# Squares made while x lands and summed down to one row, cached pages dealt one and two per step, V pages of even number multiplied by ScalarE

## The chip, the cores and the metric

The kernel is one program on all eight cores of a Trainium2 chip; each core has its own inputs and its own share of the tokens, and no core waits for another. The metric is the device time in microseconds of the slowest core. Engines are named as in the profile: PE (TensorE, matmuls), DVE (VectorE), ACT (ScalarE), POOL (GpSimd) and SP (SyncE, which here only issues loads).

## What is computed

One step of a hybrid decoder layer, for a prompt of 512 tokens and eight samples of one new token each. Cut to what matters here:

```python
u = _rmsnorm(h, g_mix)                       # x * rsqrt(mean(x*x) + eps) * g
q, k, v, z, xbc, dt = split(u @ w_in)        # 2048 -> 5648 columns
# prompt: causal differential attention over k, v, and a Mamba-2 mixer over xbc, dt, gated by z
# sample: scores of its q against 2048 cached keys in 16 pages of 128, found by a page table
s_p = einsum('bqhcd,bkhcd->bhcqk', q, k_past) * scale + bias
w = softmax(s_p ++ s_n)[:, :, 0] - lam * softmax(s_p ++ s_n)[:, :, 1]
o = einsum('bhqk,bkhd->bqhd', w[..., :p], v_past) + w_new * v_new
h = h + concat(attn, ssm) @ w_out
h = h + square(relu(rmsnorm(h) @ w_up)) @ w_down
h = h + rmsnorm(p @ w_ple) * sigmoid(h @ w_ple_gate)
```

## The kernel before, in words

**Tiling.** Weights come in 209 units of 128 x 2048 numbers (1 MB). SP loads each into a raw slot, ACT copies it rounded to the matmul's format (wh, `split_hi`, line 526), DVE writes what the rounding left (wl = raw - wh, `split_lo`, line 815), and PE multiplies: wh with both parts of the activations, then wl with the first part. x itself is split the same way into uhl. A "full" unit (X, B, K, V: 128 output features for all 516 token columns) takes 64 matmuls with wh and 32 with wl (line 1350); an "owned" unit (Q, Z, C and the whole second half) is computed for the core's own 65 tokens, 8 and 4 matmuls (lines 1410, 1414). DVE reads a full unit out of PSUM, multiplied by the row factor rstd (line 894), into xr (X, B, V) or kt (K).

**Steps.** `ORDER` is a list of steps, the same for every engine: X and Q/Z units in turn (steps 0 to 15), C and B (16 to 19), K units from step `S_K` = 20 and V units from `S_V` = 36, each in two steps (K or V, then Klo or Vlo, in which the wl matmuls run), then from `S_TWO` = 52 the second part: PLE, OUT, UP, DN and GT units. At each step ACT and DVE first bring the splits up to `AHEAD[s]` (`hi_upto`, `lo_upto`), then do `side(s)`, the work placed at that step by comparisons of s; PE does its unit, then its own `side(s)`. Engines run through their lists in order and wait for each other by semaphores, so the list order on ACT and DVE decides what stands behind a wait. In the second part PE does `side(s)` before the unit.

**The start.** ACT makes uhl from x as its five chunks land, splits the first two units (X0, X1) in halves between, and then squares x in four passes (line 560) into two buffers; DVE adds them up to `part`, four rows of 516 columns (lines 837, 842); PE sums the four over the partitions with a matrix of ones (line 1341, eight matmuls of full precision, which the profile shows as 16 records). ACT takes the root, DVE the reciprocal (line 845), and only then can DVE read X0. PE's order is X0 and X1, Q0, the sum of squares, Q1, Q2, Q3, X2.

**Pages.** The sample's 16 K pages and 16 V pages (128 x 1024) go through four buffers. POOL gathers them with indirect DMAs (`gather`, line 1272): page p + 3 when page p - 1 has been used. POOL multiplies the even K pages by the query (line 1294), DVE the odd ones (line 1032), and DVE reduces all (line 1033), two pages at each of eight steps from `S_K` + 7. After the softmax over the pages (from step `S_V`, lines 1037 to 1077) POOL multiplies the odd V pages by the weights ws (line 1307) and DVE adds them (line 1086); the even ones DVE multiplies and adds head by head (line 1094), one and two pages at a step in turn from `S_V` + 5.

**Prompt attention.** For head h PE makes scores (line 1644), DVE adds the distance term and finds the maximum (lines 1129 to 1132), ACT takes the exponential (line 695), DVE makes the row factors rmat (line 1136), PE turns the weights (line 1634), ACT copies them to wt (line 702) and PE multiplies by V (line 1613); first at steps 35 and 37.

**Slots.** In the first part four raw slots serve in turn, and SP loads a unit when PE has finished the one four before it. From PLE on ten slots serve, which come free as PE finishes V4 to V7.

Of the kernel before, what the change touches and what calls it, by code (L numbers as in the profile page):

```python
# [36 lines left out]
ALU = mybir.AluOpType  # L37
# [102 lines left out]
AHEAD = [n + (1 if k in ("QZ", "C", "K", "V") or (k, t) == ("Vlo", 6) else 2) for n, (k, t) in zip(UNITS_BY, ORDER)]  # L140

# [51 lines left out]
def build(nc, d, d_out):  # L193
    with ExitStack() as ctx:
# [191 lines left out]
        k_in, v_in = sems("k_page_landed", 4), sems("v_page_landed", 4)  # L386
        k_mul, k_red, v_used = sem("k_page_multiplied"), sem("k_page_reduced"), sem("v_page_used")
# [124 lines left out]
        def _(act):  # L512
# [31 lines left out]
            for c, tiles in enumerate(X_CHUNKS):  # L544
# [3 lines left out]
                if c in (0, 2):  # L548
                    split_hi(0, c // 2)
                    split_hi(1, c // 2)  # L550
# [15 lines left out]
            hi_upto(7)  # L566
            def small_work():
# [8 lines left out]
            def side(s):  # L576
# [99 lines left out]
                if s == S_V + 3:  # L676
# [21 lines left out]
                if 0 <= h < NH and not odd:  # L698
# [107 lines left out]
        def _(dve):  # L806
# [21 lines left out]
            for k in range(KT):  # L828
# [3 lines left out]
                if k in (1, 7):  # L832
                    split_lo(0, k // 7)
                    split_lo(1, k // 7)
            emitted[0] = 2
            dve.wait_ge(x_sq, 2)
            tt(part, sqs[0], sqs[1], ALU.add).then_inc(x_red, 1)
# [9 lines left out]
            lo_upto(7)  # L847
# [988 lines left out]
```

## Time and profile before

| | us |
|---|---|
| three runs | 969.72, 971.27, 1002.27; median 971.27 |
| profiled execution, its own time | 975.1 |
| its span, on the slowest core (core 2) | 973.5 |
| spans of the eight cores | 965.5 to 973.5 |
| PE busy | 910.3 (94%) |
| DVE busy | 712.2 (73%) |
| ACT busy | 510.9 (52%) |
| POOL busy | 117.2 (12%) |
| DMA moved | 242.30 MB, 249 GB/s over the span |

Busy shares are means over stages with different limits; the windows by stage tell more. Matmuls overlap, so a busy PE need not be at its peak. A row of a timeline has its start, its length, the engine, the line of the kernel, the operation, output <- inputs, shapes and count, and in brackets how long the engine had been idle before it and what ended that. PEclk is the granted clock of TensorE as a share of the full one.

### The profile page before, as it was taken

What the parts mean: (1) busy time and instruction counts of PE and PEld (TensorE: products, weight loads), DVE (VectorE), ACT (ScalarE), POOL (GpSimd) and SP (SyncE); (2) the same over time, 40 slices, a digit from 0 to 9 for tenths busy, and PEclk for the clock granted to TensorE, in tenths of its full rate; (3) what the DMA queues carried; (4) which work ended last, traced back from release to release, by engine and by line L of the source; (5) the groups of instructions that cost most, each with busy time, mean ns of one, the idle gap of its engine ahead of it and who ended that gap; (6) DMA issues with size and microseconds to landing.
All of it is one profiled execution on the core that took longest, in us unless ns stands there. A gap on an engine that the chain in (4) does not pass through costs nothing.

```text
span 973.5 us, 14609 instructions; the slowest of 8 cores (965.5 to 973.5 us)
## 1 busy us (share of the span) xinstructions
PE 910.3 (94%) x5329; PEld 666.5 (68%) x5329; DVE 712.2 (73%) x629; ACT 510.9 (52%) x452; POOL 117.2 (12%) x111
## 2 busy tenths in 40 slices
PE   5898999999999979999999999999999999999996
PEld 5776898899799969999655655555454545454454
DVE  4766655566458975787699998887777777777774
ACT  4635543334121223222777877776765666665673
POOL 0010000023226720442000030000000000000000
PEclk9899999999999979999999999999999999999998
DMA  8744664543357643669899999999999999999980
GB/s 266 257 132 128 195 195 136 168 130 68 91 169 215 193 154 61 211 196 291 277 333 343 337 337 342 344 340 334 334 345 342 339 339 341 341 342 335 339 288 26
DMA packets 42021, 242.30 MB, mean 249 GB/s; under 512 B 9184, under 2 KB 9696, under 8 KB 15584
## 3 DMA queue, kind: packets, MB, share of 16 engines
q1 hardware_dynamic: 31104, 220.46, 69.4%
q0 software_dynamic: 4608, 16.78, 5.6%
q10 hardware_dynamic: 6240, 4.13, 1.8%
q8 instruction: 44, 0.72, 0.3%
q14 instruction: 25, 0.20, 0.1%
HBM read 239.19 MB, written 2.17 MB: 248 GB/s over the span
## 4 chain that ended last, share of the span: by engine, by line
PE 51%; DMA 25%; DVE 11%; issue 7%; ACT 4%; POOL 1%; SPq 1%; ACTq 0%; DVEq 0%; POOLq 0%
DMA raw<-in_w 21%; PE ps L1350 19%; PE ps L1410 16%; PE ps L1414 9%; DVE wl L815 4%; ACT wh L526 3%; DMA xt<-in_x 2%; DMA page<-in_cache_k,pidx 2%; DVE vsum L1094 1%; PE ps L1464 1%; PE ps L1703 1%; PE ps L1634 1%; PE ps L1341 1%; PE ps L1644 1%; PE ps L1613 1%
## 5 line engine op out<-in xcount | busy, mean ns | idle before, releaser
L815 DVE TENSOR_TENSOR wl<-raw,wh 128x2048 fp32r<-128x2048 f32 (+1 forms) x209 | 482.1, 2316 | 117.6 <-ACT wh L526 116.1
L526 ACT ACTIVATE wh<-raw 128x2048 fp32r<-128x2048 f32 (+1 forms) x209 | 392.0, 1887 | 120.1 <-DMA raw<-in_w 109.7
L1350 PE MATMUL ps<-uhl,wh 128*128 128x258 f32 x1600 | 205.9, 290 | 17.9 <-ACT wh L526 11.4
L1350 PEld LDWEIGHTS ps<-uhl,wh 128*128 128x128 f32 x1600 | 199.7, 194 | 24.8 <-issue 24.2
L1410 PE MATMUL ps<-wh,u 128*65 128x512 f32 x640 | 162.9, 396 | 1.2 <-DVE u L1195 0.7
L1410 PEld LDWEIGHTS ps<-wh,u 128*65 128x65 f32 x640 | 84.8, 136 | 59.5 <-issue 4.5
L1350 PE MATMUL ps<-uhl,wl 128*128 128x258 f32 x800 | 101.1, 284 | 0.0
L1410 PE MATMUL ps<-wh,hid 128*65 128x512 f32 x384 | 96.8, 394 | 1.8 <-ACT wh L526 1.6
L1350 PEld LDWEIGHTS ps<-uhl,wl 128*128 128x128 f32 x800 | 97.7, 189 | 0.5 <-issue 0.5
L1414 PE MATMUL ps<-wl,u 128*65 128x512 f32 x320 | 88.1, 397 | 3.4 <-DVE wl L815 3.4
L1410 PEld LDWEIGHTS ps<-wh,hid 128*65 128x65 f32 x384 | 50.9, 135 | 41.0 <-issue 7.3
L1414 PEld LDWEIGHTS ps<-wl,u 128*65 128x65 f32 x320 | 42.6, 137 | 37.8 <-issue 10.1
L1410 PE MATMUL ps<-wh,mix 128*65 128x512 f32 x256 | 64.9, 395 | 0.0
L1414 PE MATMUL ps<-wl,hid 128*65 128x512 f32 x192 | 53.0, 397 | 6.9 <-DVE wl L815 6.5
L1410 PEld LDWEIGHTS ps<-wh,mix 128*65 128x65 f32 x256 | 33.8, 136 | 22.9 <-issue 1.0
L1323 POOL TENSOR_TENSOR et<-et,ry 128x396 f32<-128x396 f32 x1 | 1.0, 952 | 392.3 <-DVE ry L1207 392.3
L1414 PEld LDWEIGHTS ps<-wl,hid 128*65 128x65 f32 x192 | 23.5, 135 | 33.7 <-issue 22.1
L1410 PE MATMUL ps<-wh,uhl 128*65 128x512 f32 (+1 forms) x160 | 38.3, 385 | 3.4 <-ACT wh L526 3.4
L590 ACT ACTIVATE cs<-xr,vec 128x512 f32<-128x512 f32 x10 | 8.2, 817 | 58.5 <-DVE xr L894 45.1
L1414 PE MATMUL ps<-wl,mix 128*65 128x512 f32 x128 | 35.0, 395 | 1.5 <-DVE wl L815 1.5
L749 ACT ACTIVATE tok<-ps 65x512 f32<-65x512 f32 x32 | 18.5, 586 | 26.8 <-PE ps L1414 24.5
L1410 PEld LDWEIGHTS ps<-wh,uhl 128*65 128x65 f32 (+1 forms) x160 | 21.4, 140 | 15.0 <-issue 4.6
(310 smaller groups left out, 742.6 us busy)
## 6 DMA issues: line engine op xcount, KB each, us to landing
raw<-in_w SPq DMA_DIRECT2D x203, 1024.0 KB, 23.3
xt<-in_x SPq DMA_DIRECT2D x3, 1032.0 KB, 17.4
raw<-in_w SPq DMA_DIRECT2D x6, 512.0 KB, 15.2
xt<-in_x SPq DMA_DIRECT2D x2, 516.0 KB, 6.8
tab<-in_tables ACTq DMA_DIRECT2D x1, 651.0 KB, 7.4
ht<-in_x ACTq DMA_DIRECT2D x1, 528.0 KB, 9.4
st<-in_state ACTq DMA_DIRECT2D x1, 512.0 KB, 5.0
out_ssm_p<-xdd ACTq DMA_DIRECT2D x1, 512.0 KB, 2.8
```

The costliest lines, as they stand in the source:

```text
L526: A(wh[HSLOT[w]][:, part_], raw[SLOT[w]][:, part_], ACT.Copy).then_inc(hi_done, 1)
L749: A(tok[g % 2][OWNED], ps[OWNED, g % 4], ACT.Copy).then_inc(tok_cp, 1)
L815: tt(wl[SLOT[w]][:, part_], raw[SLOT[w]][:, part_], wh[HSLOT[w]][:, part_].bitcast(F32), ALU.subtract).then_inc(lo_done, 1)
L1094: ins = stt(vsum[:, cols], page[p % 4][:, cols], ws[:, p, h:h + 1], vsum[:, cols], ALU.mult, ALU.add)
L1341: last = mm(ps[:, 4 + i, 0:TH], ones, part[:, c, i * TH:(i + 1) * TH], start=c == 0, stop=c == 3)
L1350: last = mm(ps[:, bank_pair(f) + i, 0:TH], block_of(w, k, lo), uhl[:, k, part_, i * TH:(i + 1) * TH], start=k == 0 and not lo and part_ == ...
L1410: mm(acc, stationary_of(rows[q], part_), moving_of(q, False), start=first and q == 0 and part_ == 0, stop=False)
L1414: last = mm(acc, stationary_of(rows[q], 0), moving_of(q, True), start=False, stop=final and q == len(rows) - 1)
L1464: last = mm(ps[0:m, b + i, 0:TH], wdthl[:, k, 0:m], uhl[:, k, x, i * TH:(i + 1) * TH], start=k == 0 and x == 0, stop=k == KT - 1 and x == 1)
L1613: last = mm(ps[:, 6, o0:o0 + OWN], vtok[:, c, h * P:(h + 1) * P], wt[h % 2][:, c], start=c == 0, stop=c == 3)
L1634: last = mm(ps[:, 6, c * OWN:(c + 1) * OWN], sco[h % 2][:, c * P:(c + 1) * P], rmat[h % 2], start=True, stop=True)
L1644: mm(ps[:, 4], qbl[h % 2], kt[:, h, 0:SEQ], start=True, stop=True).then_inc(a_mm, 1)
```

## The change

Four things are done. The squares of the first half of x are made between the chunks' arrivals, and their sum is added on DVE between two first splits; two more DVE additions bring `part` down from four rows of 516 columns to one, so that PE sums with two matmuls, and PE now does Q1 ahead of that. Splits are issued in another order: at step 1 and 3 further ahead on both engines, and at Klo and Vlo steps DVE makes one fewer before it reads PSUM. K pages are dealt to DVE one and two per step over eleven steps, which takes them to `S_V` + 1; the softmax over the pages starts at `S_M` = `S_V` + 2 and so two steps later. V pages: ACT multiplies the even ones in place, 8 activations of 128 columns each (steps `S_V` + 6 to `S_V` + 14), POOL the odd ones as before, and DVE only adds whole pages, one step after ACT. ACT's copy vo at Vlo steps moves behind the copy of wt.

```diff
+AHEAD_LO = [n - (k == "Klo" or k == "Vlo" and t < 6) for n, (k, t) in zip(AHEAD, ORDER)]
...
-        V_PAGES, START = [], 0
-        while START < PAGES:
-            V_PAGES.append(range(START, min(START + 1 + len(V_PAGES) % 2, PAGES)))
-            START = V_PAGES[-1].stop
+        K_PAGES, V_PAGES = [], []
+        for counts, pages in (([1, 2] * 5 + [1], K_PAGES), ([1, 2, 2, 2, 2, 2, 1, 2, 2], V_PAGES)):
+            for n in counts:
+                start_ = pages[-1].stop if pages else 0
+                pages.append(range(start_, start_ + n))
+        S_M = S_V + 2
...
@@ ScalarE
+                if c in (1, 2):
+                    A(sqs[c - 1], xt[:, 4 * c - 4:4 * c], ACT.Square).then_inc(x_sq, 1)
...
-            for c in range(4):
-                if c >= 2:
-                    act.wait_ge(x_red, 1)
+            act.wait_ge(x_red, 1)
+            for c in (2, 3):
                 A(sqs[c % 2], xt[:, 4 * c:4 * c + 4], ACT.Square).then_inc(x_sq, 1)
-                if c % 2:
-                    hi_upto(3 + c // 2)
             hi_upto(5)
...
-                elif kind == "Vlo":
-                    wait_read(act, FULL[("V", t)])
-                    A(vo[:, t], xr[t % 2][:, 3 + PREV:3 + PREV + N], ACT.Copy).then_inc(v_own, 1)
...
                     A(wt[h % 2], ps[:, 6, 0:4 * OWN].rearrange("p (c n) -> p c n", c=4), ACT.Copy).then_inc(b_cp, 1)
+                if kind == "Vlo":
+                    wait_read(act, FULL[("V", t)])
+                    A(vo[:, t], xr[t % 2][:, 3 + PREV:3 + PREV + N], ACT.Copy).then_inc(v_own, 1)
...
+                if S_V + 6 <= s < S_V + 6 + len(V_PAGES):
+                    for p in V_PAGES[s - S_V - 6]:
+                        if p % 2 == 0:
+                            act.wait_ge(w_ready, 1)
+                            act.wait_ge(v_in[p % 4], 16 * (p // 4 + 1))
+                            for h in range(NH):
+                                cols = slice(h * P, (h + 1) * P)
+                                ins = A(page[p % 4][:, cols], page[p % 4][:, cols], ACT.Copy, scale=ws[:, p, h:h + 1])
+                            ins.then_inc(v_mul_act, 1)
...
-                    hi_upto(AHEAD[s] + (3 if s == 1 else 0))
+                    hi_upto(AHEAD[s] + {1: 3, 3: 1}.get(s, 0))
...
@@ VectorE
+                if k == 7:
+                    dve.wait_ge(x_sq, 2)
+                    tt(part, sqs[0], sqs[1], ALU.add).then_inc(x_red, 1)
...
-            lo_upto(3)
             for c in range(2, 4):
                 dve.wait_ge(x_sq, c + 1)
                 dve.wait_ge(x_red, c - 1)
                 tt(part, part, sqs[c % 2], ALU.add).then_inc(x_red, 1)
+            lo_upto(4)
+            for n in (2, 1):
+                dve.wait_ge(x_red, 5 - n)
+                tt(part[:, 0:n], part[:, 0:n], part[:, n:2 * n], ALU.add).then_inc(x_red, 1)
             lo_upto(5)
...
-            lo_upto(7)
+            lo_upto(6)
...
-                if S_K + 7 <= s < S_K + 15:
-                    for p in range(2 * (s - S_K - 7), 2 * (s - S_K - 7) + 2):
+                if S_K + 7 <= s < S_K + 7 + len(K_PAGES):
+                    for p in K_PAGES[s - S_K - 7]:
...
-                if s == S_V:
+                if s == S_M:
                     dve.wait_ge(k_red, PAGES)
...
+                        tt(vsum, page[0] if p == 1 else vsum, page[p % 4], ALU.add).then_inc(v_used, 2 if p == 1 else 1)
...
-                    lo_upto(AHEAD[s])
+                    lo_upto(AHEAD_LO[s] + {1: 3, 3: 1}.get(s, 0))
...
@@ TensorE
-                pe.wait_ge(x_red, 3)
+                pe.wait_ge(x_red, 5)
                 for i in range(2):
-                    for c in range(4):
-                        last = mm(ps[:, 4 + i, 0:TH], ones, part[:, c, i * TH:(i + 1) * TH], start=c == 0, stop=c == 3)
+                    last = mm(ps[:, 4 + i, 0:TH], ones, part[:, 0, i * TH:(i + 1) * TH], start=True, stop=True)
...
                     own_unit(STEP_UNITS[1][0])
+                    own_unit(STEP_UNITS[1][1])
                     sum_of_squares()
-                    own_unit(STEP_UNITS[1][1])
```

DVE at the start, from the first sum of squares on: before, and then with the change (up to the last subtraction before the reading of X0, which comes next). wl is the subtraction of a unit, its number and wh's the buffers; xr is the reading of X0.

```order
L830 SCALAR_TENSOR_TENSOR uhl<-xt,gmix,uhl 128x516 x8
L837 TENSOR_TENSOR part<-sqx,sqx_121 128x2064
L815 TENSOR_TENSOR wl_56<-raw_46,wh_66 128x2048
L842 TENSOR_TENSOR part<-part,sqx 128x2064
L842 TENSOR_TENSOR part<-part,sqx_121 128x2064
L815 TENSOR_TENSOR wl_57<-raw_47,wh_64 128x2048
L815 TENSOR_TENSOR wl_54<-raw_44,wh_65 128x2048
L845 RECIPROCAL rstd<-rstd 128x516
L815 TENSOR_TENSOR wl_55<-raw_45,wh_66 128x2048
L815 TENSOR_TENSOR wl_56<-raw_46,wh_64 128x2048
L894 TENSOR_TENSOR xr_95<-ps,rstd 128x516
```

```order
L853 TENSOR_TENSOR part<-sqx,sqx_121 128x2064
L832 TENSOR_TENSOR wl_55<-raw_45,wh_65 128x1024
L847 SCALAR_TENSOR_TENSOR uhl<-xt,gmix,uhl 128x516 x8
L860 TENSOR_TENSOR part<-part,sqx 128x2064
L860 TENSOR_TENSOR part<-part,sqx_121 128x2064
L832 TENSOR_TENSOR wl_56<-raw_46,wh_66 128x2048
L832 TENSOR_TENSOR wl_57<-raw_47,wh_64 128x2048
L864 TENSOR_TENSOR part<-part 128x1032
L864 TENSOR_TENSOR part<-part 128x516
L832 TENSOR_TENSOR wl_54<-raw_44,wh_65 128x2048
L867 RECIPROCAL rstd<-rstd 128x516
L832 TENSOR_TENSOR wl_55<-raw_45,wh_66 128x2048
```

The first sum of squares moved up ahead of the last half subtraction of X1, both other additions stand before any further subtraction, two halving additions are new, and one subtraction fewer stands between the reciprocal and the reading of X0.

DVE in the K steps, from the reading of K6 to the one of K7 and the sample's own product: before, and then with the change. kt is the reading of a K unit, page the product with the query, sc the reduction.

```order
L894 TENSOR_TENSOR kt<-ps,rstd 128x516
L1033 TENSOR_REDUCE sc<-page_86 128x16
L1032 TENSOR_TENSOR page_87<-page_87,qbc 128x1024
L1033 TENSOR_REDUCE sc<-page_87 128x16
L1033 TENSOR_REDUCE sc<-page_88 128x16
L1032 TENSOR_TENSOR page_85<-page_85,qbc 128x1024
L1033 TENSOR_REDUCE sc<-page_85 128x16
L815 TENSOR_TENSOR wl_55<-raw_45,wh_65 128x2048
L894 TENSOR_TENSOR kt<-ps,rstd 128x516
L1041 TENSOR_TENSOR pr<-qt,kt 128x8
```

```order
L916 TENSOR_TENSOR kt<-ps,rstd 128x516
L1054 TENSOR_TENSOR page_87<-page_87,qbc 128x1024
L1055 TENSOR_REDUCE sc<-page_87 128x16
L832 TENSOR_TENSOR wl_54<-raw_44,wh_64 128x2048
L1055 TENSOR_REDUCE sc<-page_88 128x16
L1054 TENSOR_TENSOR page_85<-page_85,qbc 128x1024
L1055 TENSOR_REDUCE sc<-page_85 128x16
L916 TENSOR_TENSOR kt<-ps,rstd 128x516
L1055 TENSOR_REDUCE sc<-page_86 128x16
L1063 TENSOR_TENSOR pr<-qt,kt 128x8
```

Before, the subtraction of the next unit stood right ahead of each reading and four pages lay between two readings; now the reading has only pages ahead of it and three pages lie between two.

ACT in the V steps, from an exponential to the next: before, and then with the change (page is a product of a V page, 8 activations).

```order
L695 ACTIVATE sco_103,asum<-sco_103,anm 128x512
L702 ACTIVATE wt_148<-ps 128x256
L706 ACTIVATE vtok<-ps 128x4x128
L526 ACTIVATE wh_65<-raw_47 128x2048
L594 ACTIVATE vo<-xr_96 128x66
L691 ACTIVATE qbl_151<-qt 64x64 x2
L695 ACTIVATE sco_102,asum<-sco_102,anm 128x512
```

```order
L699 ACTIVATE sco_103,asum<-sco_103,anm 128x512
L706 ACTIVATE wt_148<-ps 128x256
L709 ACTIVATE vo<-xr_95 128x66
L723 ACTIVATE page_87<-page_87,ws 128x128 x8
L713 ACTIVATE vtok<-ps 128x4x128
L723 ACTIVATE page_85<-page_85,ws 128x128 x8
L531 ACTIVATE wh_65<-raw_47 128x2048
L695 ACTIVATE qbl_151<-qt 64x64 x2
L699 ACTIVATE sco_102,asum<-sco_102,anm 128x512
```

The rows on page are new; the copy vo came behind wt, and between vtok and the next unit's copy wh stands a page now.

## Rows read from the trace of the kernel before

**Rows 1.** Windows of core 2: length, busy by engine (x), granted clock, DMA share, GB/s.

```profile
375.00:446.00 71.00, 70.70 (x578) 68.61 (x576) 51.95 (x106) 18.69 (x37) 28.79 (x19) 1.00 0.59 185
500.00:935.00 435.00, 417.48 (x1820) 233.52 (x1819) 353.21 (x205) 296.18 (x210) 7.94 (x2) 1.00 1.00 339
```

**Rows 2.** Cores: span from first to last instruction, mean granted clock.

```profile
core 2: 973.5 us, clock 0.981
...
core 4: 970.7 us, clock 0.987
```

**Rows 3.** Timeline of PE at the start: start, length, work, [idle before <-releaser].

```profile
43.61 6.53 PE L1341 MATMUL ps<-part,ones 128*128 128x258 f32 x16 [3.38 <-DVE part L842]
...
59.94 7.95 PE L1350 MATMUL ps<-uhl,wh 128*128 128x258 f32 x64 [1.50 <-DVE xr L894]
...
76.43 3.48 PE L1410 MATMUL ps<-wh,uhl 128*65 128x512 f32 x8 [3.42 <-ACT wh L526]
...
84.94 0.36 PE L1350 MATMUL ps<-uhl,wh 128*128 128x258 f32 x1 [1.25 <-ACT wh L526]
```

**Rows 4.** Timeline of ACT at the start.

```profile
20.11 1.06 ACT L526 ACTIVATE wh<-raw 128x1024 fp32r<-128x1024 f32 x1 [2.00 <-DMA raw<-in_w]
...
30.38 3.75 ACT L560 ACTIVATE sqx<-xt 128x2064 f32<-128x2064 f32 x2 [0.99 <-issue]
...
36.63 3.75 ACT L560 ACTIVATE sqx<-xt 128x2064 f32<-128x2064 f32 x2 [0.71 <-DVE part L837]
```

**Rows 5.** Timeline of DVE at the start.

```profile
51.04 3.38 DVE L845 RECIPROCAL rstd<-rstd 128x516 f32<-128x516 f32 x1 [3.17 <-ACT rstd L565]
54.59 4.49 DVE L815 TENSOR_TENSOR wl<-raw,wh 128x2048 fp32r<-128x2048 f32 x2 [0.17 <-DVE rstd L845]
```

**Rows 6.** Timeline of core 4 at the start: PE, then ACT.

```profile
45.09 3.64 PE L1341 MATMUL ps<-part,ones 128*128 128x258 f32 x16
...
47.39 1.91 ACT L526 ACTIVATE wh<-raw 128x2048 fp32r<-128x2048 f32 x1 [3.94 <-DMA raw<-in_w]
```

**Rows 7.** Timeline of PE, last K units and first V units.

```profile
306.82 7.95 PE L1350 MATMUL ps<-uhl,wh 128*128 128x258 f32 x64 [2.24 <-DVE kt L894]
...
321.97 9.44 PE L1350 MATMUL ps<-uhl,wh 128*128 128x258 f32 x64 [1.63 <-DVE kt L894]
...
354.46 1.94 PE L1634 MATMUL ps<-rmat,sco 128*128 128x64 f32 x8 [6.77 <-DVE rmat L1136]
...
357.22 9.52 PE L1350 MATMUL ps<-uhl,wh 128*128 128x258 f32 x64
...
371.55 1.10 PE L1634 MATMUL ps<-rmat,sco 128*128 128x64 f32 x8
```

**Rows 8.** Waits of PE on core 4: us in total, times, longest.

```profile
PE ps L1634 <- DVE rmat L1136: 5.0, 1, 5.0
```

**Rows 9.** Timeline of DVE in the K steps.

```profile
316.95 4.16 DVE L815 TENSOR_TENSOR wl<-raw,wh 128x2048 fp32r<-128x2048 f32 x1
...
348.24 0.69 DVE L894 TENSOR_TENSOR kt<-ps,rstd 128x516 f32<-128x516 f32 x1
```

**Rows 10.** Tile page: ns min/median/max, first and last start; landing in us.

```profile
L1033 DVE TENSOR_REDUCE sc<-page x16: 1202/1220/1221, 292.2 to 344.9; 128x16 f32<-128x1024 f32 x16
...
L1094 DVE SCALAR_TENSOR_TENSOR vsum<-page,ws,vsum x56: 335/344/2516, 395.1 to 458.7; 128x128 f32<-128x128 f32 x56
...
L1086 DVE TENSOR_TENSOR vsum<-vsum,page x8: 1210/1222/1227, 393.7 to 462.6; 128x1024 f32<-128x1024 f32 x8
...
DMA to landing us min/median/max: 4.3/6.4/10.4
```

**Rows 11.** ACT: a narrow copy (timeline); form with scale column (lines: busy us, mean ns).

```profile
358.32 0.26 ACT L594 ACTIVATE vo<-xr 128x66 f32<-128x66 f32 x1 [3.09 <-DVE xr L894]
...
L547 ACT ACTIVATE uhl<-xt,gmix 128x516 fp32r<-128x516 f32 x16 | 10.4, 716 | 8.5 <-DMA xt<-in_x 8.5
```

**Rows 12.** Timeline of PE, end of the first part.

```profile
463.62 1.08 PE L1613 MATMUL ps<-wt,vtok 128*128 128x64 f32 x8 [2.68 <-ACT wt L702]
```

More of the change, by code:

```diff
@@ L386, in build @@
         k_in, v_in = sems("k_page_landed", 4), sems("v_page_landed", 4)
+        v_mul_act = sem("v_page_multiplied_by_scalar")
         k_mul, k_red, v_used = sem("k_page_multiplied"), sem("k_page_reduced"), sem("v_page_used")
@@ L549, in _ @@
                     split_hi(0, c // 2)
+                if c in (1, 2):
+                    A(sqs[c - 1], xt[:, 4 * c - 4:4 * c], ACT.Square).then_inc(x_sq, 1)
+                if c in (0, 2):
                     split_hi(1, c // 2)
@@ L566, in _ @@
             hi_upto(7)
+            act.wait_ge(vec_in, 16)
             def small_work():
@@ L675, in side @@
                         .then_inc(z_act, 1)
-                if s == S_V + 3:
+                if s == S_M + 3:
                     act.wait_ge(sm_sub, 1)
@@ L833, in _ @@
                     split_lo(0, k // 7)
+                if k == 7:
+                    dve.wait_ge(x_sq, 2)
+                    tt(part, sqs[0], sqs[1], ALU.add).then_inc(x_red, 1)
+                if k in (1, 7):
                     split_lo(1, k // 7)
             emitted[0] = 2
-            dve.wait_ge(x_sq, 2)
-            tt(part, sqs[0], sqs[1], ALU.add).then_inc(x_red, 1)
-            lo_upto(3)
             for c in range(2, 4):
@@ L1054, in side @@
                     tt(yt, yt, bc2(V["g_ssm"], N), ALU.mult).then_inc(z_vec, 1)
-                if s == S_V + 2:
+                if s == S_M + 2:
                     dve.wait_ge(sm_pe, SM_A)
@@ L1059, in side @@
                     ts(md[0:16], ident[0:16, 0:16], mx1[0:16], None, ALU.mult).then_inc(sm_md, 1)
-                if s == S_V + 3:
+                if s == S_M + 3:
                     dve.wait_ge(sm_pe, SM_B)
@@ L1066, in side @@
                     dve.tensor_reduce(rsu, sc.rearrange("p g h -> p h g"), AX, ALU.add).then_inc(sm_sum, 1)
-                if s == S_V + 4:
+                if s == S_M + 4:
                     dve.wait_ge(sm_pe, SM_C)
@@ L1077, in side @@
                     tt(wn, pair(snm, 2)[:, :, 0], pair(snm, 2)[:, :, 1], ALU.add).then_inc(w_ready, 1)
-                if S_V + 5 <= s < S_V + 5 + len(V_PAGES):
-                    for p in V_PAGES[s - S_V - 5]:
-                        dve.wait_ge(w_ready, 1)
-                        if p:
-                            dve.wait_ge(v_used, p)
+                if S_V + 7 <= s < S_V + 7 + len(V_PAGES):
+                    for p in V_PAGES[s - S_V - 7]:
                         if p % 2:
                             dve.wait_ge(v_mul, p // 2 + 1)
-                            tt(vsum, vsum, page[p % 4], ALU.add).then_inc(v_used, 1)
+                        else:
+                            dve.wait_ge(v_mul_act, p // 2 + 1)
+                        if p == 0:
                             continue
-                        dve.wait_ge(v_in[p % 4], 16 * (p // 4 + 1))
-                        for h in range(NH):
-                            cols = slice(h * P, (h + 1) * P)
-                            if p == 0:
-                                ins = ts(vsum[:, cols], page[0][:, cols], ws[:, p, h:h + 1], None, ALU.mult)
-                            else:
-                                ins = stt(vsum[:, cols], page[p % 4][:, cols], ws[:, p, h:h + 1], vsum[:, cols],
-                                          ALU.mult, ALU.add)
-                        ins.then_inc(v_used, 1)
+                        if p > 1:
+                            dve.wait_ge(v_used, p)
+                        tt(vsum, page[0] if p == 1 else vsum, page[p % 4], ALU.add).then_inc(v_used, 2 if p == 1 else 1)
                 if s == S_TWO + 1:
@@ L1565, in side @@
                     last.then_inc(smp_mm, 1)
-                if s == S_V + 2:
+                if s == S_M + 2:
                     pe.wait_ge(sc_max, 1)
@@ L1580, in side @@
                     last.then_inc(z_sum, 1)
-                if s == S_V + 3:
+                if s == S_M + 3:
                     pe.wait_ge(sm_md, 1)
                     mm(ps[:, 7, 160:176], ones[0:16], md[0:16], start=True, stop=True).then_inc(sm_pe, 1)
-                if s == S_V + 4:
+                if s == S_M + 4:
                     pe.wait_ge(sm_sum, 1)
```

## The prediction

> **What bounds the kernel now.** I read the windows first, then PE's timeline, then the timelines of the engines it waits for. The windows [rows 1] split the span in two. From 500 to 935 us the DMA engines are at a share of 1.00 and move 340 GB/s: that half only streams weights, and no engine's saving shortens it. Before it (375 to 446 us) the share is 0.59 while PE is busy in 70.70 of 71 us: there PE paces, since a weight slot is refilled only when PE has used it. So the end is the moment PE leaves the first part, plus a stream of fixed length. A microsecond off PE's path before about 460 us should come off the end, one after it should not.
>
> On that path PE's timeline shows three loose places. At the start [rows 3] the sum of squares (L1341) begins after 3.38 us of idle and takes 6.53, and first X products wait again at 59.94, 76.43 and 84.94. Around the last K unit [rows 7] PE waits 2.24 and 1.63 us for DVE's reading of K units (kt), then 6.77 for the row factors (rmat); the 64-matmul groups at 321.97 and 357.22 take 9.44 and 9.52 instead of 7.95, and the eight matmuls at 354.46 take 1.94 instead of 1.10, because the granted clock fell to its lower level (1.2 GHz) around PE's idle stretches. At the end it waits 2.68 for a scalar copy [rows 12].
>
> **Start of the kernel, core 2.** Two of the four square passes (1.9 us each, a pair is 3.75 [rows 4]) move to where ACT idles for x and weights to land, 2.00 us before the row at 20.11 and nearly as much before its neighbours; I cost them at nothing, and were x to land all at once, 3.75 us would come back. The other pair then runs at 30.38 to 34.1 instead of ending at 40.4. DVE still has two full adds (about 2.3 us each for 2,064 columns, from 1.22 for 1,024 [rows 10]) and two subtractions wl (4.49 for two [rows 5]) to do, then the new halving adds of 1,032 and 516 columns, 1.2 + 0.7 by the same rate. 34.7 + 2.3 + 4.5 + 1.9 plus gaps is about 43.8. PE meanwhile does two owned units instead of one: the sum ended at 50.1 and X waited from 58.4, so the three units between cost 2.8 each; the first ended at 40.2, the second ends at about 43.1. So the sum starts at 43.8 as before, but is 2 matmuls instead of 8: 6.53/4 = 1.6 at the lower clock, 3.64/4 = 0.9 by core 4's row [rows 6]. x is summed at 45.1, 5.0 earlier. Between the root and the first reading of X stood a reciprocal (3.38) and two subtractions (4.49) [rows 5]; one moves behind the reading: 2.2 more. **X2 starts 7.2 earlier**, at 52.7.
>
> What is late next is a chain through both small engines. Unit 7's copy goes ahead of it, which ends the wait of 3.42, but the next copy still stands behind lambda's exponential, and DVE has now one subtraction more in front of that and one fewer after. I carry about 8 us to X3 (84.94). Ends: 5 if the displaced subtractions cost their 2.2, 13 if the waits of 3.42 and 1.25 and the 1.5 of slow clock at 76.43 all went too. I stay at 8, because the chain is serial.
>
> Core 4 gets less. Its first sum did not wait; it ran at 45.09 for 3.64 [rows 6]. Now one more owned unit (2.8) stands ahead and 0.9 replaces 3.64: nothing won there. The next copy waits 3.94 for its weights to land anyway. Only the subtraction behind the root is won: I take 3 (0 to 8).
>
> **K pages.** Up to its reading of the last K unit DVE has 12 pages instead of 16. A page costs 1.22 (reduction) or 2.44 (its product too) [rows 10], 1.83 on average: 7.3 us less. The reading of a K unit no longer stands behind a subtraction, 2.3 us, 4.16 in the worst row [rows 9]. PE finished the last K unit at 335.3 (321.97 + 9.44 + 3.9, the 32 matmuls of its low part at half of 7.95), and DVE read it at 348.24 [rows 9]: 13 us late. 7.3 + 2.3 to 4.2 and the removed queueing for pages come to about that. From the reading to rmat it is 6.2 us (348.24 to PE's start at 354.46), with page 12's reduction 7.4, and PE has the next unit (11.8) in the meantime, so rmat is in time with some 4 us of slack. That takes out 2.24 + 1.63 + 6.77 = 10.6, plus the slow clock: 1.5 + 1.6 + 0.8, and as much again as the last for the scores product between (estimate 0.9): 4.8. **15.4 on core 2**; on core 4 the long wait is 5.0 [rows 8], so 13. Lower end 5, if a rest of the page queue remains; nothing but these waits is on PE's path, so the upper end is 15.4. The covered work: pages 12 to 15 (7.3 us) now lie beside V units, where DVE is busy 51.95 of 71 us [rows 1]; without that cover they would cost what they cost before.
>
> **V pages.** DVE loses eight times 8 scalings: seven pages at 8 x 344 ns less overlap, about 2.2 us, plus one of 1.65, and adds seven pages at 1.22 [rows 10]. That is some 8 us off an engine that has slack. ACT gains 64 multiplications of 128 columns, a form the trace does not show. Bounds for one: 0.26, a 66-column copy, and 0.72, the same form at 516 columns [rows 11]. Nearest in width is the first; on the line between the two it is 0.32. A page: 2.6 us (2.1 to 5.7), in all 21 us (17 to 46) beside 18.69 of 71 that ACT works now [rows 1]. POOL keeps its eight products and all gathers. The new wait is ACT's own: page 4 can be gathered only when page 0 has been added, one step before ACT wants it, and behind ACT's wait stand the copy of the next weight unit and the next exponential. Landing takes 6.4 in the median [rows 10], PE's step pair about 14.5, and the copied unit is needed a pair later: costed at nothing. The softmax moves two steps later with its two small PE products; weights are ready one step before V pages need them.
>
> **End of the first part.** The copy of wt no longer stands behind the copy of V's own rows; PE is then held by the reading of the last V unit. Of the 2.68 [rows 12] I take 1.8 (0 to 2.6).
>
> **The sum.** Core 2: 8 + 15.4 + 1.8 = 25 off 973.5. Core 4: 3 + 13 + 1.8 = 18 off 970.7 [rows 2] = 953, so core 4 becomes the slowest. The profiled execution took 975.1, 1.6 over its span: 954.5. It is 3.8 above the median of the runs (971.3), mostly core 2's own excess, which is cut more than the others; I take 1.5 off: **953 us**, 1.9% under the median.
>
> **The rivals.** *A, the forecast*: 0.58, range 948 to 958.
>
> *B, the page queue keeps part of the wait*: POOL gathers page p + 3 only after page p - 1 is reduced, and multiplies in order. With landings like the longest, 10.4 [rows 10], instead of 6.4 at two pages in a row, rmat comes 8 us later, 4 more than its slack; slow clock adds 3. For it: the row at 316.95, where 2.3 us of DVE work took 4.16. Against: three pages per pair instead of four. Time 960, chance 0.20. The Trainium skill ("SBUF — State Buffer", two separate sides) says that VectorE and GpSimd share a port pair held for a whole instruction. By that rule each such block costs DVE one more POOL instruction; 4.16 against 2.25 [rows 5, 9] agrees.
>
> *C, core 4 gains what core 2 does* (landings there were chance): 25 off all, 948; chance 0.12.
>
> *D, slower*: ACT becomes the pace of the V steps. It decides once page wait and products exceed the time ACT has per pair: at 5.7 a page and a landing of 10.4, a pair holds 11.4 + 4 of wait + the present 4 = 19.4 against 14.5; five pairs lose 25, and the slow clock after each idle 1.5, 32 in all, and rmat late again costs 10. 953 + 42 = 995. Against: both ends at once are needed, and ACT is idle three quarters of that stretch. Chance 0.04. The Trainium skill ("ScalarE: Activation LUTs", rules for kernel authors) says to multiply on VectorE, not ScalarE; by that rule this rival is the direction to fear, and no run here shows the form yet.
>
> *E, the change does nothing for the end*, because the stream was binding earlier than the windows suggest: 970. Against it, a DMA share of 0.59 [rows 1]. Chance 0.06.
>
> **Numbers.** The range 944 to 964 holds A, C and two thirds of B. A measurement of this kernel tells about 2%, that is below 951.8 or above 990.7. Faster: C and under half of A, 0.40. Slower: D, 0.04. Same: 0.56.
>
> **What would show it.** On core 2 X2 starts near 53 and X3 near 77; L1341's successor takes under 2 us. No wait over 1 us for kt, and none or a short one for rmat; the groups of 64 all take about 8 us. A page's eight multiplications take 2.1 to 3.3 us. DMA is at its full rate some 18 to 25 us earlier, and the stream keeps its length. Wrong would be: PE waits on ACT's copies in V steps, an rmat wait of over 5 us, or an earlier start of the stream that the end does not follow.

## The result and the profile after

The changed kernel took **957.03 us** (median of four runs, 955.78 to 958.14; one profiled at 955.78), the kernel before 971.27 beside it: a ratio of 0.9857, 95% interval 0.9837 to 0.9878. That is 1.4% less, inside the 2% that I called no change. The forecast was 953, its range 944 to 964. In some executions of any of these kernels cores of one die show a lower granted clock and take longer (1002.27 us for the kernel before); all medians and means in this document leave such executions and cores out.

The page of the slowest core, core 4, then the windows of core 2, which answer to [rows 1], and the same stretch of core 4 with two short ones behind it (the last three columns are granted clock, DMA share and GB/s).

```profile
span 954.2 us, 14595 instructions; the slowest of 8 cores (943.6 to 954.2 us)
PE 903.8 (95%) x5317; PEld 665.5 (70%) x5317; DVE 694.6 (73%) x574; ACT 527.9 (55%) x516; POOL 116.2 (12%) x111
```

```profile
375.00:446.00 71.00, 69.52 (x564) 67.11 (x562) 42.73 (x62) 38.49 (x102) 29.69 (x20) 1.00 0.64 219
500.00:935.00 435.00, 423.26 (x1873) 239.54 (x1872) 360.04 (x213) 306.19 (x221) 7.94 (x2) 1.00 0.98 338
```

```profile
375.00:446.00 71.00, 66.37 (x516) 63.41 (x515) 41.22 (x56) 34.21 (x93) 29.32 (x20) 0.95 0.65 213
...
440.00:450.00 10.00, 8.57 (x75) 8.47 (x74) 5.92 (x5) 7.25 (x13) 1.16 (x1) 1.00 1.00 360
450.00:460.00 10.00, 8.25 (x48) 6.45 (x47) 8.48 (x8) 4.54 (x4) 0.00 (x0) 0.83 0.39 152
```

The second half is the same stream. In the first, DVE is lighter (42.73 us busy against 51.95) and ACT heavier (38.49 against 18.69), as intended; but on core 4 PE is no longer busy throughout: 66.37 of 71 us, where it was 71.00 before. The last row shows who paces: from 450 to 460 us the DMA share falls to 0.39. By the kernel's order the ten slots are then full and stay full until PE goes on, and between 440 and 475 us SP's own waits are for PE (24.2 us in one line, the longest 9.7).

**The start.** PE on core 2, then on core 4; answers to [rows 3, 6].

```profile
48.05 1.03 PE L1355 MATMUL ps<-part,ones 128*128 128x258 f32 x4
...
57.44 1.36 PE L1428 MATMUL ps<-wl,uhl 128*65 128x512 f32 x4 [2.78 <-DVE wl L832]
58.60 9.18 PE L1364 MATMUL ps<-uhl,wh 128*128 128x258 f32 x64
...
82.17 9.39 PE L1364 MATMUL ps<-uhl,wh 128*128 128x258 f32 x64 [2.79 <-ACT wh L531]
```

```profile
46.89 1.03 PE L1355 MATMUL ps<-part,ones 128*128 128x258 f32 x4
...
56.45 9.36 PE L1364 MATMUL ps<-uhl,wh 128*128 128x258 f32 x64
...
80.23 9.45 PE L1364 MATMUL ps<-uhl,wh 128*128 128x258 f32 x64 [2.80 <-ACT wh L531]
```

The last two rows of each core are the first products of X2 and X3. The sum takes 1.03 us instead of 6.53 and 3.64. X2 comes 1.3 us earlier on core 2 and 4.0 on core 4 (60.5 before), X3 2.8 and 5.3 (85.5 before).

**K units.** PE on core 2; answers to [rows 7].

```profile
316.67 7.96 PE L1364 MATMUL ps<-uhl,wh 128*128 128x258 f32 x64
...
328.76 8.27 PE L1364 MATMUL ps<-uhl,wh 128*128 128x258 f32 x64
...
340.71 1.00 PE L1648 MATMUL ps<-rmat,sco 128*128 128x64 f32 x8
```

No brackets: the waits for kt and for rmat are gone, on this core and on the seven others, and with them the slow groups of 9.44 and 9.52.

**V units.** Here something new stands. Core 4, one V step: POOL, ACT, DVE and PE, each a timeline.

```profile
413.80 0.98 POOL L1287 DMA_INDIRECT page<-in_cache_v,pidx  x1 [0.16 <-issue]
415.82 1.37 POOL L1287 DMA_INDIRECT page<-in_cache_v,pidx  x1 [1.05 <-DVE vsum L1111]
421.57 2.22 POOL L1322 TENSOR_TENSOR page<-page,ws 128x1024 f32<-128x1024 f32 x1 [4.38 <-DMA page<-in_cache_v,pidx]
...
426.93 1.91 POOL L1322 TENSOR_TENSOR page<-page,ws 128x1024 f32<-128x1024 f32 x1
```

```profile
424.35 2.45 ACT L723 ACTIVATE page<-page,ws 128x128 f32<-128x128 f32 x8 [4.99 <-DMA page<-in_cache_v,pidx]
```

```profile
426.98 2.96 DVE L1111 TENSOR_TENSOR vsum<-vsum,page 128x1024 f32<-128x1024 f32 x1 [1.78 <-ACT page L723]
429.86 0.21 DVE L1135 COPY xo<-ps 128x64 f32<-128x64 f32 x1
```

```profile
430.21 1.94 PE L1648 MATMUL ps<-rmat,sco 128*128 128x64 f32 x8 [4.21 <-DVE xo L1135]
```

Read upwards: PE waits 4.21 us for xo, a copy of 0.21 by which DVE takes the last head's product out of PSUM, and for which the kernel makes PE wait before the next one; the copy stands behind an addition, the addition behind ACT's product, the product behind page 10, which was gathered at 413.80 and landed 10.5 us later. The addition itself takes 2.96 us instead of 1.22, beside POOL's product at 426.93, and that is 1.7 of the 4.21. PE then runs the eight matmuls at the lower clock (1.94 instead of 1.00). Seven of the eight cores show waits for xo, of 1.2 to 4.2 us. The long ones (2.9 to 4.2, cores 4, 6 and 7) have this chain, with ACT idle for a landing. Most of the short ones (1.2 to 1.8) have another: two additions stand behind a subtraction that had waited 3.77 us for ACT's copy wh, and that copy behind a page's product.

**The end of the first part**, core 4: ACT, DVE, PE; answers to [rows 12].

```profile
444.52 2.44 ACT L723 ACTIVATE page<-page,ws 128x128 f32<-128x128 f32 x8
446.87 1.90 ACT L531 ACTIVATE wh<-raw 128x2048 fp32r<-128x2048 f32 x1
448.67 0.63 ACT L589 ACTIVATE mix<-yt 128x528 fp32r<-128x528 f32 x1
449.20 0.36 ACT L706 ACTIVATE wt<-ps 128x256 f32<-128x256 f32 x1
```

```profile
448.87 2.29 DVE L832 TENSOR_TENSOR wl<-raw,wh 128x2048 fp32r<-128x2048 f32 x1 [2.15 <-ACT wh L531]
451.07 0.70 DVE L897 TENSOR_TENSOR mix<-yt,mix 128x528 fp32r<-128x528 f32 x1
451.69 0.69 DVE L916 TENSOR_TENSOR xr<-ps,rstd 128x516 f32<-128x516 f32 x1
```

```profile
449.81 1.08 PE L1627 MATMUL ps<-wt,vtok 128*128 128x64 f32 x8 [1.43 <-ACT wt L706]
452.63 1.09 PE L1637 MATMUL ps<-tab,xr 128*128 128x128 f32 x4 [1.75 <-DVE xr L916]
```

vo no longer stands ahead of wt, but a page's product, a unit's copy and mix do, and they hold the reading of V7 too: 1.43 + 1.75 instead of one wait (2.68 on core 2, 2.59 on core 4).

### The profile page after: what moved, and what is told of

It is laid out like the page before. It is cut to its first block, busy times and chain, and to the rows that moved or that the text cites. A ratio compares the mean times of both kernels' runs of the same rounds, so it can differ in the third digit from the quotient of the medians.

```text
span 954.2 us, 14595 instructions; the slowest of 8 cores (943.6 to 954.2 us)
## 1 busy us (share of the span) xinstructions
PE 903.8 (95%) x5317; PEld 665.5 (70%) x5317; DVE 694.6 (73%) x574; ACT 527.9 (55%) x516; POOL 116.2 (12%) x111
## 4 chain that ended last, share of the span: by engine, by line
PE 62%; DMA 22%; DVE 6%; issue 5%; ACT 4%; POOL 1%; DVEq 0%; SPq 0%; ACTq 0%; POOLq 0%
PE ps L1364 25%; DMA raw<-in_w 20%; PE ps L1424 18%; PE ps L1428 10%; DVE wl L832 3%; ACT wh L531 2%; DMA page<-in_cache_v,pidx 2%; PE ps L1412 1%; PE ps L1478 1%; PE ps L1717 1%; ACT page L723 1%; PE ps L1658 1%; PE ps L1648 1%; PE ps L1546 1%; PE ps L1672 0%
## 5 line engine op out<-in xcount | busy, mean ns | idle before, releaser
L832 DVE TENSOR_TENSOR wl<-raw,wh 128x2048 fp32r<-128x2048 f32 (+1 forms) x209 | 474.1, 2277 | 106.9 <-ACT wh L531 104.9
L1364 PEld LDWEIGHTS ps<-uhl,wh 128*128 128x128 f32 x1600 | 201.8, 195 | 22.4 <-issue 21.7
L916 DVE TENSOR_TENSOR xr<-ps,rstd 128x516 f32<-128x516 f32 x18 | 12.5, 692 | 36.2 <-PE ps L1364 36.2
## 6 DMA issues: line engine op xcount, KB each, us to landing
xt<-in_x SPq DMA_DIRECT2D x3, 1032.0 KB, 14.2
raw<-in_w SPq DMA_DIRECT2D x6, 512.0 KB, 13.1
```

The costliest lines, as they stand in the source:

```text
L832: tt(wl[SLOT[w]][:, part_], raw[SLOT[w]][:, part_], wh[HSLOT[w]][:, part_].bitcast(F32), ALU.subtract).then_inc(lo_done, 1)
L916: tt(pair(dst, TH), ps[:, bank_pair(f):bank_pair(f) + 2, 0:TH], pair(rstd, TH), ALU.mult)\
L1364: last = mm(ps[:, bank_pair(f) + i, 0:TH], block_of(w, k, lo), uhl[:, k, part_, i * TH:(i + 1) * TH], start=k == 0 and not lo and part_ == ...
```

## The experiments

One table holds what all timelines show, each as a mean over the cores of one execution: X3, the start of its first group; H0, the first product of the weights of head 0 (L1648's line); H0 to H5 and H5 to H7, the same product of heads 5 and 7 (two V units a pair of steps, 14.6 us each without a wait, so 29.2); H7 to L, where L is the end of the last product with V. The kernels ran on several chips; on one of them (A) the kernel before took 970.5 to 972.0, on the other (B) 979.2, so ratios are compared, and times only within a chip. `after` and `before` are the first two profiled executions. Means of start_only are over cores 0 to 5, of k_only over cores 2 to 7.

| kernel, chip | ratio (interval) | X3 | H0 | H0-H5 | H5-H7 | H7-L | L | median |
|---|---|---|---|---|---|---|---|---|
| before | 1 | 84.6 | 352.6 | 75.8 | 29.3 | 11.9 | 469.6 | 971.3 |
| after | 0.9857 (.9837-.9878) | 78.4 | 335.3 | 73.6 | 33.1 | 13.1 | 455.1 | 957.0 |
| v_dve, B | 0.9845 (.9821-.9868) | 79.0 | 336.3 | 76.9 | 32.3 | 11.4 | 456.9 | 963.9 |
| start_only, B | 0.9947 (.9926-.9968) | 79.3 | 347.9 | 76.0 | 29.4 | 12.9 | 466.2 | 974.8 |
| k_only, B | 0.9911 (.9883-.9938) | 83.7 | 340.8 | 76.9 | 31.8 | 11.5 | 460.9 | 969.5 |
| xo_first, B | 0.9871 (.9846-.9896) | 78.9 | 336.2 | 74.3 | 30.0 | 18.4 | 458.9 | 966.1 |
| after_again, A | 0.9836 (.9795-.9878) | 78.7 | 335.4 | 73.3 | 33.5 | 12.6 | 454.8 | 956.8 |
| deal11, A | 0.9956 (.9932-.9979) | 78.6 | 335.5 | 73.2 | 29.2 | 27.5 | 465.4 | 967.0 |
| no_gather, A | 0.9808 (.9756-.9860) | 78.8 | 335.8 | 73.2 | 29.4 | 13.0 | 451.4 | 952.4 |
| end_order, A | 0.9801 (.9761-.9842) | 78.2 | 335.1 | 73.7 | 31.7 | 9.6 | 450.1 | 952.6 |
| no_k, A | 0.9933 (.9908-.9957) | 78.3 | 347.1 | 75.4 | 29.2 | 9.8 | 461.5 | 963.3 |
| both_orders, A | 0.9835 (.9816-.9853) | 78.7 | 335.6 | 74.3 | 29.6 | 13.2 | 452.7 | 953.6 |
| sm_one, A | 0.9789 (.9773-.9804) | 78.5 | 336.5 | 74.0 | 29.2 | 9.1 | 448.8 | 951.3 |
| sm_one_k, A | 0.9829 (.9806-.9852) | 78.2 | 337.7 | 74.5 | 29.2 | 9.2 | 450.6 | 953.9 |

Its last two columns are the frame of the forecast: on A the median less L is 500.9 to 503.3 for all eight kernels, though L varies by 17 us. What PE saves or loses before L is saved or lost at the end.

**v_dve**: who multiplies (the edit in short).

```diff
-    ACT: the products of even V pages
-    DVE, p even: tt(vsum, vsum, page[p % 4], ALU.add)
+    DVE, p even: 8 x stt(vsum[:, cols], page[p % 4][:, cols], ws[:, p, h:h + 1], vsum[:, cols], mult, add)
```

> The change without its ScalarE part: the even V pages are again multiplied and added by DVE, head by head, in the change's own dealing (one and two pages a step from S_V + 7); start, K pages and softmax as changed. Theory Q (the product on ACT keeps each page in its buffer about a step longer, so gathers come late and DVE's page additions hold the copy of xo and with it PE): the waits of 1.2 to 4.2 us before L1648's successor vanish on all cores, V6 to V7 take 14.6 us again, 952 to 954 us. Theory L (the gathers meet a weight stream that begins 18 us earlier; who multiplies does not matter): the waits stay at 1 to 4 us and the time stays at 957. Theory D (DVE's 8 us of work come back onto a path that has no slack): waits grow, 960 or more.

0.9845, not to be told from the change itself (0.9857 and 0.9836). The xo waits did not go; they changed cause, and the longest stands one head earlier. Core 4, DVE and PE:

```profile
405.02 1.22 DVE L1098 TENSOR_TENSOR vsum<-vsum,page 128x1024 f32<-128x1024 f32 x1
406.41 4.30 DVE L1106 SCALAR_TENSOR_TENSOR vsum<-page,ws,vsum 128x128 f32<-128x128 f32 x8 [0.17 <-DVE vsum L1098]
410.63 0.21 DVE L1132 COPY xo<-ps 128x64 f32<-128x64 f32 x1
```

```profile
410.99 1.58 PE L1645 MATMUL ps<-rmat,sco 128*128 128x64 f32 x8 [3.10 <-DVE xo L1132]
```

Here DVE's own queue is too long: two pages a step cost it 5.5 us. The wait is 3.1 on all eight cores, without any landing in it. But 2.1 of the 5.5 is again POOL's product beside it (1.90 us from 408.12 on): the same eight instructions take 2.18 where none runs beside them. So about two thirds of this wait come from that product, which meets the second page of the step, and no run takes it away. Theory Q fell in the form I gave it, and theory L was not shown either. What both kernels share is the dealing: nine steps instead of eleven.

**start_only**: the start alone.

> The kernel before with the change's start alone (squares made between chunks, halving additions, two summing matmuls, the order of the first splits). If the start is worth what the traces of before and after show at X2 (1.3 us on core 2, 4.0 on core 4, 9.3 on core 0) and this passes through the K waits to the end: 967 to 970 us, a ratio of 0.996 to 0.999. If the K waits take it back because DVE's page work is what ends last there: 971. If the forecast's 7.2 us on core 2 were right but hidden by landings of x in that one execution: 964.

X3 at 79.3, 5.3 us before the 84.6 of the kernel before, H0 4.7 and L 3.4 earlier, and 0.53% of the time, 5 us: a little more than I had expected. The K waits did not take it back.

**k_only**: the K part alone.

> The kernel before with the K part alone: pages dealt one and two a step over eleven steps, one subtraction fewer before each reading at Klo and Vlo steps, the softmax two steps later, and V pages dealt denser but still multiplied by DVE. The K waits (2.24, 1.63 and 6.77 on core 2, with their slow clock) go, 15.4 us by the forecast and 14 to 15.6 by the traces. Theory Q: no V waits, 956 to 958. Theory L: V waits of 2 to 5 us, 960 to 962.

0.9911 (0.9883 to 0.9938). With start_only's 0.53% this makes 1.42%, and the whole change measured 1.43 and 1.64: the ScalarE part adds nothing that these runs can tell. On every core the K waits are gone and a wait for xo of 3.09 to 3.11 us stands before the sixth head: the V steps pay although nothing of the ScalarE part is there.

**xo_first**: DVE's page additions moved behind the copy of xo.

```diff
-                if S_V + 7 <= s < S_V + 7 + len(V_PAGES): ...    # page additions
                 if s in AV_AT: ...                               # the copy of xo
+                if S_V + 7 <= s < S_V + 7 + len(V_PAGES): ...
```

> The changed kernel with one edit: on DVE the page additions of a V step stand behind the copy of xo instead of ahead of it. Theory Q and theory L both: PE no longer waits for xo (4.2 us on core 4, 3.8 on core 6, 2.9 on core 7), and the time falls by 2 to 5 us to 952 to 955, unless the late additions then hold the next reading (xr), which would return half of it. Theory S (the end is set by a weight stream that V7's start does not govern): 957.

H5 to H7 fell to 30.0 (waits of 1.6 and 1.8 for xo stay on two cores), H7 to L rose to 18.4, and the ratio did not improve. The late page now meets the end; PE on core 4:

```profile
448.26 1.94 PE L1627 MATMUL ps<-wt,vtok 128*128 128x64 f32 x8 [4.69 <-ACT wt L706]
...
452.78 1.09 PE L1637 MATMUL ps<-tab,xr 128*128 128x128 f32 x4 [2.58 <-DVE xr L916]
```

**after_again**: the change beside the next three.

> The changed kernel as it is, beside the three that follow, on their chip. Ratio to the kernel before 0.984 to 0.988 as measured first (0.9857); PE waits of 1 to 4 us for xo in the V steps on most cores, and about 3 to 5 us for wt and the last xr at the end of the first part. If these waits came from one execution's landings alone, half of the cores would show none.

All eight cores wait for xo (1.3 to 4.2 us). The waits belong to the kernel, not to one execution.

**deal11**: V pages [2, 2, 1, 1, 2, 1, 1, 2, 1, 1, 2] over eleven steps.

> The changed kernel with V pages dealt [2, 2, 1, 1, 2, 1, 1, 2, 1, 1, 2] over eleven steps instead of [1, 2, 2, 2, 2, 2, 1, 2, 2] over nine, so that a buffer's next page is wanted three steps after the one before it and not two. Theory C (the V steps cost because the two steps lost to the softmax made the dealing dense: four buffers, a landing of 6.5 us, a product and an addition do not fit in two steps): the waits for xo in V steps go, V6 to V7 take 14.6 us on every core, 2 to 4 us less; the last two pages are added one step after the last V unit, where PE waits for them (L1605), which may give 1 to 3 us back; 953 to 957 against 957. Rival D (DVE and ACT simply have too much work there): no change in the waits, 957 to 960.

Theory C's main part holds on every core: H5 to H7 is 29.2, no wait for xo anywhere. But the bill at the end was 8.6 to 10.2 us, not 1 to 3. Core 1, DVE, then PE:

```profile
449.42 4.49 DVE L832 TENSOR_TENSOR wl<-raw,wh 128x2048 fp32r<-128x2048 f32 x2 [5.17 <-ACT wh L531]
453.83 2.55 DVE L1111 TENSOR_TENSOR vsum<-vsum,page 128x1024 f32<-128x1024 f32 x2
```

```profile
456.52 3.54 PE L1605 MATMUL ps<-ones,vsum 128*128 128x1 f32 x16 [8.68 <-DVE vsum L1111]
```

I had not counted what is queued ahead of the last additions: two subtractions of 4.49, and the 5.17 that they wait for ACT.

**no_gather**: the gathers of V pages 4 to 15 are left out. The four pages that landed first are multiplied and added again and again, so no product waits for a landing; the waits for a buffer to be used are kept.

> The changed kernel without the gathers of V pages 4 to 15: the four pages that landed first are multiplied and added again and again, 6.3 MB less is moved, everything else runs as it did. Theory C: every wait of ACT and POOL for a page's landing is gone, and with them PE's waits for xo (1 to 4 us) and half of those at the end; PE leaves the first part 3 to 6 us earlier. Rival D: PE's waits stay as they are, since the same products and additions stand on the same engines. The stream behind it should keep its length if it begins where PE leaves the first part.

H5 to H7 29.4 and no wait for xo on any core; at the end 1.12 for wt and up to 1.75 for xr stay. L is 3.4 us earlier, the time 4.4. With this the landing is shown as the first link of the chain in the changed kernel, and ACT's and DVE's work at this dealing as affordable.

**end_order**: the last V step in another order.

```diff
-                if s <= S_TAIL and s != S_TWO:
+                if s <= S_TAIL and s not in (S_TWO - 1, S_TWO):
                     hi_upto(...)                      # lo_upto on DVE
                 if s <= S_TAIL:
                     side(s)                           # wt on ACT, xr on DVE; mix no longer in it
+                if s == S_TWO - 1:
+                    ...                               # mix
-                if s == S_TWO:
+                if s in (S_TWO - 1, S_TWO):
                     hi_upto(AHEAD[s])
```

> The changed kernel with another order at one step, the last of V: on ACT and DVE the copy and the subtraction of the second PLE unit and those of mix stand behind the copy of wt and the reading of xr instead of ahead of them. If the waits at the end of the first part (1.1 to 1.5 us for wt, 1.2 to 3.3 for xr) are on the path that sets the end: both go, 3 us less, 953 to 955, unless PE then waits for the second PLE unit's copy (1 us). If the stream hides them: 957.

952.6: H7 to L fell from 12.6 to 9.6 us, L and the time by 4.7 and 4.2. The edit touches only H7 to L, so 3.0 is what it gives; the other 1.7 lies between H5 and H7, ahead of the edit, and differs by execution. The intervals of the two ratios overlap.

**no_k**: the change with K pages, softmax and dealing of V pages as before.

> The change without its K part: start and ScalarE products as changed, but K pages two a step over eight steps, the softmax from S_V as before, and V pages one and two a step over eleven steps (ACT from S_V + 4, DVE from S_V + 5). Theory C (the V waits come from the dense dealing that the later softmax forces, each page's landing, product and addition having two steps): no waits for xo in V steps although ACT multiplies; the K waits of the kernel before (1.9, 1.6, 5 to 7 us with slow clock) are back; about as start_only, ratio 0.994 to 0.997. Theory Q (ACT's product itself, one step more in the buffer): V waits of 1 to 4 us on top, ratio 0.998 to 1.001.

H5 to H7 is 29.2 with ScalarE multiplying: at the old dealing its products cost PE nothing. H0 is back at 347.1 with the K waits (1.9, 1.6, 4.9 to 5.2). H7 to L is 9.8, 2.1 less than before.

**both_orders**, **sm_one**, **sm_one_k**: towards a better version. The second puts the softmax one step later instead of two and gives the V pages ten steps, the third changes its K dealing.

> The changed kernel with both edits tried apart: at the last V step splits and mix behind wt and xr (which alone gave 0.9801 against 0.9836), and in V steps the page additions behind xo (which alone moved the waits from the V steps to the end, 0.9871 on another chip). If the end no longer has anything behind the late page: 3 to 5 us less than end_order's 952.6 where the kernel before has 970.5, a ratio of 0.975 to 0.978. If the late page then holds ACT's copy of wt all the same: 0.980 to 0.984.

> both_orders with the softmax one step later instead of two: K pages [1, 2, 1, 2, 2, 1, 2, 1, 2, 2] over ten steps, V pages [2, 2, 1, 2, 1, 2, 1, 2, 1, 2] over ten. Theory C: most recycled pages then have three steps, landings are waited for less, and the V waits go: ratio 0.973 to 0.977, unless K waits of 1 to 3 us come back, as pages 13 to 15 then stand closer behind the reading of K7 (rmat): 0.977 to 0.980.

> sm_one with its ten K steps dealt [2, 2, 1, 2, 1, 2, 1, 2, 1, 2] instead of [1, 2, 1, 2, 2, 1, 2, 1, 2, 2]: the step that reads K7 then has one page behind the reading, as in the changed kernel, and not two. sm_one's waits for rmat (1.7 us on core 0, 2.2 on core 2, 1.9 on core 7) go with the 2.4 us of page work ahead of them, and the slow clock after them: on core 2 the first V units take 13.3 us again instead of 17.0. Ratio 0.975 to 0.978 against 0.9789. If the earlier start of the dealing starves on landings instead: kt waits of about 1 us at K5 and K6 and 0.979.

both_orders missed: its L is 2.6 us later than end_order's, since the late page again stands ahead of wt (waits of 1.4 to 3.1). sm_one is the fastest kernel of the study, 951.3 and 0.9789: no wait over 0.8 us in any V step or at the end, on any core, though three cores wait 1.7 to 2.2 for rmat. Its advantage over the plain end_order is within both intervals. sm_one_k missed outright: seven cores wait 1.4 to 3.6 for rmat. On core 2 the reading of K7 now comes 5.1 us after PE has gone on to V0 (2.2 in sm_one, 1.3 in the change), since two pages stand ahead of it and one waits for POOL; and the one page behind it is an odd one, which DVE multiplies and reduces (2.44), where the change has an even one (1.22). I had counted pages behind the reading, not those ahead, nor their kind.

## Why the forecast held, and where it missed

Taken as means of eight cores, from before to after: X3 came 6.2 us earlier, the stretch from X3 to H5 shrank by 13.3, H5 to H7 grew by 3.8 and H7 to L by 1.2: 14.5 off L. The median fell by 14.2.

*The stream of fixed length*: right as a frame, by the table. In the two profiled executions it was not: from L to PE's end they took 492.3 and 487.1 on average, one execution 3.8 us above its median and the other 1.3 under. Of the 16.5 us by which core 4's span fell, 9.0 lie before L, where the sum had 17.8. That its span of 954.2 lies near the 952.7 of the sum is luck by the other 7.5.

*Start, core 2, 7.2 and 8 us*: missed, 1.3 and 2.8. The work shrank as computed: from PE's first owned unit to X2 it was 22.6 us and is 16.1, which is 6.5 of the 7.2. But the first two units ended 5.2 us later, at 42.5 instead of 37.3. Before, X2 stood between 58.5 and 60.6 on all cores however early they had their weights, as the squares came last; now it follows the first units by 14.6 to 16.1, and lies between 51.3 and 58.6. The step that failed is the hidden assumption that core 2's landings are a property of core 2: in the twelve profiled executions with this start its X2 begins anywhere from 51.8 to 58.6. *Start, core 4, 3 us*: 5.3 at X3, within its bounds (0 to 8).

*K pages, 15.4 and 13 us*: right within 1.3. X3 to V6 shrank by 14.1 on core 2 and by 13.0 on core 4, and k_only and no_k show the same waits going and staying with this part alone. Rival B's kept waits appear on no core.

*V pages, costed at nothing*: this step failed. It cost 3.8 us on average and 7.0 on core 4 (H5 to H7: 36.2). The sizes in it were right: a page's product takes 2.45 us against 2.6 estimated. Core 4, tile page:

```profile
L723 ACT ACTIVATE page<-page,ws x64: 384/390/403, 378.7 to 446.6; 128x128 f32<-128x128 f32 x64
...
DMA to landing us min/median/max: 4.2/6.5/15.3
```

The Trainium skill ("ScalarE: Activation LUTs", what a table load costs) gives 186 ns + 0.833 a column, 93 more for a scale column and 93 less by overlap. That makes, as an estimate, 0.29 us for each of the eight, and the trace nearly agrees (2.45 / 8 = 0.31). The Trainium skill's rule to multiply on VectorE ("ScalarE: Activation LUTs", rules for kernel authors) changed nothing that v_dve could measure.

What I had not priced is the rate. I named the very place (a page gathered one step before ACT wants it), compared a landing of 6.4, the median of all pages, with a pair of 14.5 and stopped there; page 10 on core 4 took 10.5 to land, and the addition beside POOL's product took 1.7 longer than I had priced it. In that pair a buffer must also be multiplied (2.45), wait for the next step's addition and for the next gather's turn on POOL, four pages in a pair, because the later softmax left nine steps for sixteen pages. That it is the dealing and not the engine is shown from both sides: deal11 changes only the dealing and has no wait for xo, no_k keeps ScalarE at the old dealing and has none, v_dve and k_only keep the dealing without ScalarE and have one, though of another kind (DVE's queue, not a landing). The landings themselves were hardly slower than before: of the V pages gathered from 385 us on, the longest took 10.1 to 13.0 us on cores 4 to 7 before and 9.1 to 12.8 after, without a wait of over 1 us for xo before. And the victim is PE, since the copy of xo stands behind the additions.

*End of the first part, 1.8 us gained*: 1.2 lost on average. The mechanism was right (no_k has 2.1 gained with the same order of vo and wt); in the change a page's product came to stand there beside a unit's copy and mix. end_order moves the copy and mix alone and gets 3.0 back; what the product costs there no run shows by itself.

*The slowest core*: core 4 in two of the four executions, core 0 and core 1 in the others, so this was luck. *Signs named in advance*: the sum under 2 us, no kt and rmat waits, groups near 8 us but for two at the start (9.2 to 9.5) and those after a long xo wait, products of 2.45: seen. X2 near 53 and X3 near 77 on core 2: not seen. The stream starting 18 to 25 us earlier: seen in part, as core 4's DMA share from 440 to 450 us is 1.00 instead of 0.82, but falls to 0.39 in the ten after. PE waiting in V steps, a sign against the forecast: seen, through DVE's copy and not ACT's.

Left open: why some landings take 10 us and more, before and after, and others 4, and how much of it comes from weights loaded at the same time. No run separates page and weight traffic. (The 15.3 in the row above is one of the first four pages, gathered by 350 us and not wanted before 378.)

## What to carry to other kernels

When work is dealt in steps through a ring of buffers, price the ring (the buffers that the pages take in turn) and not only each engine's busy time: landing, product, addition and the waiting for each one's turn must fit into buffers divided by pages per step, and moving the start of the dealing later tightens it. Put what the critical engine waits for ahead of work that may itself wait, and look at the last step separately, since a delay that is taken out of the middle turns up there (xo_first, deal11). A wait set by data landing differs from execution to execution: do not forecast it from one core.

## What the runs showed of the hardware

An instruction of DVE that has two inputs in SBUF is stretched by about what is left of a POOL product that runs beside it. Core 2 of sm_one, DVE, POOL, then PE:

```profile
334.18 2.19 DVE L1059 TENSOR_TENSOR pr<-pr,tab 128x16 f32<-128x16 f32 x1
```

```profile
333.92 2.43 POOL L1307 TENSOR_TENSOR page<-page,qbc 128x1024 f32<-128x1024 f32 x1 [2.56 <-DMA page<-in_cache_k,pidx]
```

```profile
341.25 1.94 PE L1646 MATMUL ps<-rmat,sco 128*128 128x64 f32 x8 [2.18 <-DVE rmat L1146]
```

A product of 16 columns, 0.18 us on core 2 of the changed kernel, took 2.19, and PE's wait of 2.18 has that size. The additions in V steps take 1.22 alone; beside a product of POOL (1.91) they take 2.7 to 3.6 where it starts with or after them, and 1.5 to 2.4 where it is partly over. In nine cases of the changed kernel's two executions it is POOL's product that is longer (2.0 to 2.5) and the addition keeps its 1.22. The eight steps of v_dve take 2.18 alone and 4.30 beside one. The Trainium skill ("SBUF — State Buffer", two separate sides) says that such an instruction and one of GpSimd that reads SBUF exclude each other for their whole length; the trace agrees.

PE's granted clock fell to its lower level (1.2 GHz) after idle stretches of 2.2 to 4.2 us at the start, in K and in V steps: on core 4 the granted clock is 0.50 of the full one from 430.0 to 432.2 us, and the eight matmuls at 430.21 took 1.94 instead of 1.00; it is 0.82 on the mean of the group at 80.23, and the groups of 64 at 80.23 and 82.17 took 9.4 instead of 7.95. After the short waits for xo (1.2 to 1.8 us) the eight mostly took 1.08.
